# A three-stage encoder layer on eight cores: all cached keys cast in the first stage, buffers of two stages laid over each other, next-stage loads begun inside the stage before

### What is the reference?

```
hn   = rmsnorm(x, g_norm1);  proj = hn @ w_in            # 2048 -> 6144, bf16 products
q, k, v, gb, gc, hc = split(proj)                        # each 1024 wide
q, k = rmsnorm per head (8 heads x 128)
o_attn = stick_breaking(q, concat(cache_k, k), concat(cache_v, v))   # strictly causal
   # z = q.k/sqrt(128);  w[t,s] = sigmoid(z) * prod_{s<j<t} sigmoid(-z_j)
u = gc * hc;  o_conv = gb * conv3_causal(u)
x = x + concat(rmsnorm(o_attn), rmsnorm(o_conv)) @ w_out
h2 = rmsnorm(x, g_norm2)
x = x + (silu(h2 @ w_gate) * (h2 @ w_up)) @ w_down       # 2048 -> 5632 -> 2048
return x, k, v, conv state      (prompt and sample)
```

### What does the change do?

`stage_a` casts all 16 pieces of the cached keys: POOL issues one such DMA ahead of each of its 16 copies into `hblk`, each waiting for the one two before it. `stage_mix` casts none. The buffers `xk` (`xb` in `stage_a`, then `kTh` and `Vh`), `big2` (weights of `stage_a`, then `hTo` and scratch of the convolution, then `w_out` and the FFN's buffers) and `late` serve several stages, and loads of the next stage are issued as their parts come free: the first half head after the norm of block 31, four pieces of convolution weights after the last key product of quarter 0, frames 0 and 1 and the second half head in SP's last steps. The sample block's projections come in the order k, q, v. In `stage_mix` the products of the convolution start at unit 2 instead of 18, `wt` has two buffers instead of three, the sample mask is 128 columns wide and read with a repeat, quarters 1 and 2 of `w_out` are loaded after the convolution. In `stage_tail` the normalised blocks are turned by DMAs on SP's queue from two buffers `hn`; PE's transposes and the copies after them go.

```diff
@@ build
+            big2 = sb("big2", [128, 24576], BF, esM)
+                xk = sb("xk", [128, 8192], BF, esQ)
+                late = sb("late", [128, NOWN], F32, esQ)
+def half_head(xk, other, i):
+    t = xk[:, (1 - i) * 4096:(2 - i) * 4096] if i < 2 else other[:, :]
+    return t[:, 0:2048], t[:, 2048:4096].rearrange("p (b c) -> p b c", c=256)
+TILES = ((0, 390), (390, 390), (780, 324))
+def frames_of(big2, ti):
+    n = TILES[ti][1]
+    return big2[:, ti * 8192:ti * 8192 + 16 * n].rearrange("p (k t) -> p k t", t=n)
+def conv_weights(big, i):
+    return big[:, i * 2048:(i + 1) * 2048].rearrange("p (k n) -> p k n", n=128)
@@ stage_a
-        xb = [sb(f"xb{i}", [128, D], F32, es) for i in range(2)]
+        xb = [xk[:, i * 4096:(i + 1) * 4096].bitcast(F32) for i in range(2)]
+            if bi == SMP:
+                steps += [(bi, kind) for kind in ("k0", "k1", "q0", "q1", "v0", "v1")]
+                def load_head(hf):
+                    k, v = half_head(xk, None, hf)
+                    sp.dma_start_transpose(out=k.unsqueeze(1), in_=d["k_keep"][hf * 2048:(hf + 1) * 2048, 0:128]).then_inc(ahead["kv"][hf], 16)
+                    sp.dma_start(out=v, in_=d["v_keep"][0, :, hf * 8:(hf + 1) * 8, :]).then_inc(ahead["kv"][hf], 16)
+                def load_frames(ti, kind):
+                    T0, n = TILES[ti]
+                    sp.wait_ge(s_mm, use_of[SMP, kind] + 1)
+                    sp.dma_start(out=frames_of(big2, ti), in_=d["h_keep"][:, :, T0:T0 + n]).then_inc(ahead["h"][ti], 16)
...
+                    if bi == SMP:
+                        sp.wait_ge(s_hn, SMP)
+                        load_head(0)
+                        turned(sp, SMP)
+                        sp.dma_start(out=d["h_keep"][:, :, 1040:NCV], in_=hnT[SMP % 3][:, :, :64]).then_inc(s_hs[0], 16)
+                    if bi < NB:
+                        store(bi - 1)
+                sp.wait_ge(s_kn, kn_of[SMP, "k1"])
+                sp.wait_ge(s_z, 1)
+                sp.dma_start_transpose(out=knew[:, :, :64], in_=kbf[SMP % 3][:64, :]).then_inc(s_kT, 16)
+                sp.dma_start(out=d["k_s"][:, :], in_=k32[:64, :]).then_inc(s_ko, 16)
+                load_frames(0, "k1")
+                turn_queries(SMP)
+                for sm, n in ((s_ks[0], 11), (s_ks[1], 11), (s_ks[2], 10), (s_vs[0], 8), (s_vs[1], 8)):
+                    sp.wait_ge(sm, 16 * n)
+                load_head(1)
+                load_frames(1, "v0")
+                sp.wait_ge(s_v, v_of[SMP])
+                sp.dma_start(out=d["v_s"][:, :], in_=v32[:64, :]).then_inc(s_vo, 16)
...
+                        c = 2 * i + m
+                        if c >= 2:
+                            pool.wait_ge(ahead["ck"][m], 16 * i)
+                        pool.dma_start(out=d["ck_keep"][ck_rows[c], :], in_=d["ck"][ck_rows[c], :]).then_inc(ahead["ck"][m], 16)
                         pool.tensor_copy(out=hblk[i % 2]...
+                pool.wait_ge(s_mm, use_of[SMP, "k0"] + 1)
+                for q in range(4):
+                    c0 = 3072 + 1024 * (1, 2, 0)[q % 3] + (q // 3) * 128
+                    pool.dma_start(out=conv_weights(big, q), in_=w_in_v[:, :, c0:c0 + 128]).then_inc(ahead["wc"][q], 16)
@@ stage_mix
-            if it >= 18 and units[it]['h'] is not None:
+            if it >= 2 and units[it]['h'] is not None:
-        wt = [sb(f"wt{i}", [128, 2, 512], BF, es) for i in range(3)]
+        wt = [sb(f"wt{i}", [128, 2, 512], BF, es) for i in range(2)]
-                load_half(0, 0)
-                for ti, (T0, n) in enumerate(tiles):
-                    sp.dma_start(out=hTo[:, :, T0:T0 + n], ...
-                    if ti == 0:
-                        load_half(0, 1)
+                T0, n = tiles[2]
+                sp.dma_start(out=hTo[2], in_=d["h_keep"][:, :, T0:T0 + n]).then_inc(s_h[2], 16)
                 load_half(1, 0)
-                for q in range(4):
-                    load_w(q)
-                cast_keys(0)
-                cast_keys(1)
-                load_values(0)
-                load_values(1)
...
-                        if smp_unit[c] - 28 == it:
-                            cast_keys(c)
+                        if c < 2 and it == 6:
+                            load_values(c)
+                    if it == at_o[23] + 3:
+                        pool.wait_ge(s_csum, 24)
+                        pool.wait_ge(s_mc, 24)
+                        for nn in range(1, 3):
+                            pool.dma_start(out=big2[:, (nn - 1) * 8192:nn * 8192].rearrange("p (k n) -> p k n", n=512),
+                                           in_=w_out_v[:, :, nn * 512:(nn + 1) * 512]).then_inc(s_wo[nn], 16)
-                        if ui >= 3:
-                            dve.wait_ge(s_O, ui - 2)
+                        if ui >= 2:
+                            dve.wait_ge(s_O, ui - 1)
@@ stage_tail
-        hn = sb("hnc", [128, D], BF, es)
+        hn = [sb(f"hnc{i}", [128, D], BF, es) for i in range(2)]
-                sp.wait_ge(s_hn, 9)
+                for m, R in mblocks:
+                    sp.wait_ge(s_hn, m + 1)
+                    sp.dma_start_transpose(out=mix[:, :, m * 128:m * 128 + R], in_=hn[m % 2][:R, :]).then_inc(s_h[m], 16)
-                for nn in range(1, 4):
-                    pool.dma_start(out=wo[nn], ...
+                pool.dma_start(out=wo[3], in_=w_out_v[:, :, 1536:2048]).then_inc(s_wo[3], 16)
-                    if G == 0:
-                        need = max(min(9, (T0 + n + 127) // 128), 7 if c == 1 else 0)
-                        pe.wait_ge(s_hA, need)
-                        pe.wait_ge(s_hD, need)
+                    if G == 0 and f == 0:
+                        for m in range(T0 // 128, min(9, (T0 + n + 127) // 128)):
+                            pe.wait_ge(s_h[m], 16)
-                            transpose_h(m)
-                            move(m)
```

More of the change, by code:

```diff
@@ L174, in stage_a @@
         for bi in range(WAVE, NB):
-            steps += [(bi, kind) for kind in kinds + (("q0", "q1") if queries(bi) else ())]
+            if bi == SMP:
+                steps += [(bi, kind) for kind in ("k0", "k1", "q0", "q1", "v0", "v1")]
+            else:
+                steps += [(bi, kind) for kind in kinds + (("q0", "q1") if queries(bi) else ())]
         for bi, kind in steps:
@@ L222, in load_x, with turn_queries @@
                     sp.dma_start(out=xb[bi % 2][:rows(bi), :], in_=src).then_inc(s_x[bi % 2], 16)
+                def turn_queries(bi):
+                    c0 = (bi // 4) * 128
+                    sp.wait_ge(s_kn, kn_of[bi, "q1"])
+                    sp.dma_start_transpose(out=qT[:, :, c0:c0 + rows(bi)], in_=qbf[:rows(bi), :]).then_inc(s_qT, 16)
                 def store(bi):
@@ L286, in _ @@
                 sp.wait_ge(s_qT, 16 * n_q)
-                for i in range(3):
-                    sp.wait_ge(s_ks[i], 16 * (11 if i < 2 else 10))
                 sp.wait_ge(s_ko, 16 * n_o)
-                sp.wait_ge(s_vo, 16 * n_o)
-                for i2 in range(2):
-                    sp.wait_ge(s_vs[i2], 16 * 8)
-                    sp.wait_ge(s_hs[i2], 16 * (5 if i2 == 0 else 4))
+                sp.wait_ge(s_hs[0], 80)
+                sp.wait_ge(s_hs[1], 64)
             @blk.gpsimd
@@ L302, in _ @@
                                        in_=w_in_v[:, half * 8:(half + 1) * 8, c0:c0 + 512]).then_inc(s_w[i][half], 16)
+                ck_rows = [slice((15 - c) * 256, (16 - c) * 256) for c in range(16)]
                 pool.memset(knew[:], 0.0).then_inc(s_z, 1)
@@ L632, in _ @@
             def _(pool):
+                w_out_v = d["w_out"].rearrange("(kc p) n -> p kc n", p=128)
                 cvv = d["cv"].rearrange("(P p m) n -> P p m n", p=128, m=2)
-                def cast_keys(c):
-                    if c >= 2:
-                        pool.wait_ge(s_ck[c % 2], 16 * (c // 2))
-                    rows = slice((15 - c) * 256, (16 - c) * 256)
-                    pool.dma_start(out=d["ck_keep"][rows, :], in_=d["ck"][rows, :]).then_inc(s_ck[c % 2], 16)
                 def load_values(c):
@@ L697, in _ @@
                             load_w(q)
-                    for c in range(2, 16):
-                        if smp_unit[c] - 28 == it:
-                            cast_keys(c)
-                        if smp_unit[c - 2] + 4 == it:
+                    for c in range(16):
+                        if c < 2 and it == 6:
+                            load_values(c)
+                        if c >= 2 and smp_unit[c - 2] + 4 == it:
                             load_values(c)
@@ L730, in scores @@
                                       start=hh == 0, stop=False)
-                        pe.matmul(pS[b][:, 0, :], lhsT=identb[:, :], rhs=masksb[:, 0:512], start=False, stop=True)
-                        ins = pe.matmul(pS[b][:, 1, :], lhsT=identb[:, :], rhs=masksb[:, 512:1024], start=True, stop=True)
+                        for m in range(2):
```

(10 more changed lines are left out.)

144 lines of the change are left out of this document (54 added, 90 removed).

### What did one profiled run look like?

The page is one execution under the profiler, slowest core; times in us unless marked ns, Lnnn a source line. Parts: engine busy times, 40 slices in busy tenths (PEclk is TensorE's granted clock), DMA queues, the critical chain, the costliest instruction groups (busy, mean ns, idle before and its releaser), DMA issues. The chain is left out here.

```text
span 2363.6 us, 37176 instructions; the slowest of 8 cores (2311.9 to 2363.6 us)
## 1 busy us (share of the span) xinstructions
PE 2100.8 (89%) x12039; PEld 1099.5 (47%) x12039; DVE 1234.0 (52%) x2367; ACT 735.9 (31%) x1956; POOL 200.1 (8%) x221
## 2 busy tenths in 40 slices
PE   4699999999158887788877999999999999999998
PEld 2244444444025444344433455555555555555553
DVE  2144433343147877688843635555555555555556
ACT  2345555454157766576710310000000000000000
POOL 0100000000101121121110010100100000000000
PEclk9899999999579999899988999999999999999999
DMA  9988889884999698689579073463474464364343
GB/s 205 166 205 157 171 167 173 152 161 79 101 133 121 99 117 85 69 116 97 97 166 160 1 112 54 70 92 54 63 98 55 57 101 59 54 97 65 54 72 152
DMA packets 369947, 254.54 MB, mean 108 GB/s; under 512 B 212064, under 2 KB 345568, under 8 KB 364064
## 3 DMA queue, kind: packets, MB, share of 16 engines
q0 software_dynamic: 169888, 119.55, 38.8%
q1 hardware_dynamic: 199872, 132.62, 31.8%
HBM read 297.66 MB, written 47.53 MB: 146 GB/s over the span
## 5 line engine op out<-in xcount | busy, mean ns | idle before, releaser
L1338 DVE TENSOR_TENSOR x<-x,pD 128x512 f32<-128x512 f32 x748 | 457.4, 680 | 1.0 <-PE pD L1232 1.0
L468 PE MATMUL pKV<-wA,hnT 128*128 128x512 bf16 (+1 forms) x1584 | 350.5, 381 | 9.0 <-DMA wA<-w_in 7.9
L1195 PE MATMUL pGU<-mix,big 128*128 128x364 bf16 (+1 forms) x2112 | 346.1, 317 | 0.7 <-DVE big L1329 0.7
L1279 ACT ACTIVATE big<-pGU 128x364 f32<-128x364 f32 x132 | 62.3, 473 | 896.3 <-PE pGU L1195 896.2
L1232 PE MATMUL pD<-big 128*128 128x512 bf16 x1408 | 337.8, 379 | 0.7
L1329 DVE TENSOR_TENSOR big<-pGU,big 128x364 bf16<-128x364 f32 x132 | 70.6, 535 | 466.4 <-PE pGU L1206 462.0
L1195 PEld LDWEIGHTS pGU<-mix,big 128*128 128x128 bf16 x2112 | 204.5, 98 | 138.0 <-issue 9.3
L805 PE MATMUL pX<-hTo,big 128*128 128x390 bf16 (+1 forms) x1152 | 234.6, 323 | 32.9 <-DMA big<-w_in 26.1
L468 PEld LDWEIGHTS pKV<-wA,hnT 128*128 128x128 bf16 (+1 forms) x1584 | 156.1, 99 | 198.5 <-issue 15.1
L1232 PEld LDWEIGHTS pD<-big 128*128 128x128 bf16 x1408 | 127.5, 97 | 174.7 <-issue 77.3
L396 DVE SCALAR_TENSOR_TENSOR kbf<-pKV,rk,gkb 128x128 bf16<-128x128 f32 (+1 forms) x264 | 74.1, 343 | 224.7 <-ACT rk L344 224.2
(11 more groups left out here) (148 smaller groups left out, 2059.8 us busy)
## 6 DMA issues: line engine op xcount, KB each, us to landing
xb<-x_ctx SPq DMA_DIRECT2D x32, 1024.0 KB, 7.5
big<-w_gate POOLq DMA_DIRECT2D x22, 1024.0 KB, 13.2
big<-w_down POOLq DMA_DIRECT2D x22, 1024.0 KB, 8.1
big<-w_in POOLq DMA_DIRECT2D x24, 512.0 KB, 16.5
wu<-w_up POOLq DMA_DIRECT2D x11, 1024.0 KB, 19.6
big<-w_up POOLq DMA_DIRECT2D x11, 1024.0 KB, 19.8
k_keep<-kbf SPq DMA_DIRECT2D x32, 256.0 KB, 7.6
v_keep<-vst SPq DMA_DIRECT2D x16, 512.0 KB, 12.8
```

Of the source, the lines that this page charges most:

```text
L468: ins = pe.matmul(pKV[use % 6][:R, :], lhsT=lhsT, rhs=w[wi][:, kc, :], start=kc == 0, stop=kc == 15)
L1195: ins = pe.matmul(pGt[b][:, :n], lhsT=wg[wi][:, kc, f * 128:(f + 1) * 128], rhs=mix[:, kc, T0:T0 + n], start=kc == 0, stop=kc == 15)
L1338: dve.tensor_tensor(out=xs, in0=xs, in1=pD[c % 4][:, :], op=ALU.add).then_inc(s_x, 1)
```

### How fast was the old version?

| | us |
|---|---|
| median of 3 runs (2366.48 to 2368.36) | 2366.72 |
| profiled execution | 2365.14 |
| its span on the slowest core (core 4) | 2363.6 |
| spans of the 8 cores | 2311.9 to 2363.6 |
| PE busy | 2100.8 (89%) |
| DVE / ACT / POOL busy | 1234.0 / 735.9 / 200.1 |
| DMA moved, mean | 254.54 MB, 108 GB/s |

### What was expected?

PE was taken to bound the stages and DMAs their seams. The terms -7.6, -39.7, -26.1, -3, -20.3, -13.0 and +4 sum to -105.7: 2259.4 against 2365.1, with 1.6 about 2261 us as median; range 2228 to 2305.

### Faster or slower?

The edit saved 3.4% of the run time.

The changed kernel takes 2287.34 us (median of 4), the kernel before, run beside it, 2367.54. The ratio is 0.9656, 95% interval 0.9623 to 0.9689: 3.1 to 3.8% faster. The forecast was 2261, in a range from 2228 to 2305; the time lies in the range, 26 us above the forecast.

The account below looks back on a forecast made before the run.

Parts of the forecast that it names:

- Start of the second stage: Seam between first and second stage: loads issued earlier, TensorE idles 22 us before the first scores; -7.6 us (-27 to +24).
- Rival 2: Seam between stages: SP's last transposing DMA takes 36.59 us again, frames 1 half of 28.47; +31, 2292 us; chance 0.13.
- Second wait for values: Second stage, eighth unit: the second half head has landed by then, so the wait for its values goes; -39.7 us.
- Rest of the second stage: Waits for `w_in`, cached keys and values, 36.1 us: casts leave, other transfers stay, 10 us left; -26.1 us (0 to -36.1).
- the next step: Second stage, convolution started 16 units earlier: late units lose up to 9 us, early ones gain; 0 (-9 to +9).
- Clock restarts: Between attention units of the second stage: three restarts at half clock go with their stalls, 1 us each; -3 us (0 to -6).
- Two buffers `wt`: Second stage: VectorE's product waits for the output two units back, which is covered; 0 (up to +7 us).
- Tail: Wait for `w_out` goes with its restart, -20.3 us; PE's transposes and waits for them go, -13.0 us.
- First stage: Sixteen casts come in, hidden by 13.0 us of margin per transpose except at the start; +4 us (0 to +12.9).
- Rival 1: First stage: casts only move their DMA time, so it grows by 11 to 99 us instead of 4; 2268 to 2356; chance 0.11.
- Rival 4: First stage, 8 cast pairs: transposes beside casts take 36.59 us, each group 23.6 late; slower than before, 2446 us; chance 0.05.
- rivals 2 and 3: The latter, second stage: waits for weights stay at 36.1 us, at other units, with restarts; +29, 2290 us; chance 0.07.

### Why was the prediction right, and where it was not?

On core 4 the changes add up, from the last product of each stretch to the next: first stage +6.6, start of the second -7.8, rest of the second -69.5, tail to the first FFN product -33.8, FFN +3.7, together -100.7.

**Start of the second stage, -7.6.** 22 forecast, 21.84 measured on core 4. The total is right by luck. Of the terms, the long transposing DMA took 7.9 us to issue where 15 were taken, and frames 1 0.6 where 5 were; what fills the rest is the turning of the sample block's queries (until 598.3, TensorE done at 592.9) and the 6.0 of the store of `v_s`, which the forecast left out. It also left out POOL's four loads: on core 4 they end within 0.1 us of SP's list, on the others from 6.3 before it to 0.5 after. Rival 2 (53 us) did not come.

**Second wait for values, -39.7.** Gone on all cores (0 to 2.9). Its cause is shown: 14 to 29 us of it come back with the casts in the second stage, the first two behind the meeting, and with the casts alone moved it falls to 8 to 19 (14 to 45 on the same cores before). What was left then went with the loads begun ahead.

**Rest of the second stage, -26.1 with 10 left.** The size is right (8.4 left on core 4, 0.6 to 9.9 elsewhere), the reason mostly wrong. "The casts leave" does not by itself remove the waits for `w_in`: with all casts back they are 1.5 to 10.2, with the casts gone and the convolution at unit 18 they are 9 to 22. A part the casts do have: moved alone they took 19 to 30 down to 12 to 27, and nine of them back gave 2 to 33. These waits scatter, too, 0 to 19 in three profiles of the same second stage. The greater part the earlier start removes, which the next step had entered at 0 (±9) and which is worth 24 us per core, 5 to 13 of them through `w_out`. Two errors that cancel leave a right sum; only undoing one part at a time showed them.

**Clock restarts, -3.** No run isolates it.

**Two buffers `wt`.** The waits at `wt` on core 4 are 13.9 + 10.5 us now, 15.5 + 8.1 before: nothing, as forecast.

**Tail, -20.3 - 13.0 = -33.3.** -33.8 measured, and both terms hold. A wait for transposes, which the prediction named as a sign of being wrong, shows behind it in the FFN, 2.7 us on core 4 and 1.8 on core 0, none elsewhere; 3 had been allowed for.

**First stage, +4 (0 to +12.9).** This step failed. On core 4 it is +6.6 (592.9 against 586.25), within the bounds, but by another path than the forecast's: TensorE waits for turned blocks as long as before (14.5 against 14.2), and the new wait is for keys, whose store SP issues behind block 4's long transpose. And the later casts are not free. The step set a margin of 13.0, read from one transpose that took 3.8 us beside no cast (216.94 to 220.77), against a cast that lands in 5.7 to 11.2 us. These are the least and the median of the earlier trace rows; half of the casts there land later, up to 67.6. On the late cores the casts' median is 10.8 to 13.6, and core 1's transposes among them land after up to 26.7: the margin is used up. Measured there: +26 to +40. Rival 1 was told for all cores, +11 to +99; in the second profile of the kernel it came true on three cores of eight, one each of three pairs. It drew on the Trainium skill, by which DMAs run on the same 16 DMA engines whichever engine issued them ("DMA: Bandwidth & Descriptors", "Issuing engines are not separate DMA queues"). The doubled casts agree, at 6 to 9 us each. Rival 4, slower than before, took twice the casts, and there only the core mean is slower.

**From core 4 to the kernel.** The forecast took the core that ended last before, and said that faster ones would end near the same time. Core 0, whose waits stand in the earlier trace rows, did, at 2268.7; all ended at 2249 to 2289. In the kernel before, the late core of a pair was late in good part through its waits for values (71.6 on core 4, 46.9 on core 5; 20 to 47 us of the 37 to 44 between neighbours); with these gone, other places decide which is late, and by how much: in the execution profiled first the clock of cores 2 and 3, in the second the first stage. The time is the latest of eight, 23 to 28 above the core mean. That this mean, 2260.6 in the first runs, equals the forecast is chance, since the forecast was made for core 4. It is luck, too, that the time lies in the range: its upper end was drawn for rivals 2 and 3 and the lower end of 1, and what came was a spread between the cores that no term has.

### What carries over to other kernels?

Work out a change on the core that ends last, but forecast the time as the latest of all cores: take the spread of spans from the profile and ask of each wait that goes whether it made that spread, and of each load that is added whether it makes a new one. Do not hold one transfer's margin against another's median: half of them take longer, and delays add up over a stage. Here seven or eleven single casts kept the neighbours together, sixteen in pairs held up three cores of eight by 20 to 36 us, and thirty-two cost all four cores compared 90 or more. When a change has many parts that promise the same gain, undo them singly even if the sum came out right.

### What did the runs show of the hardware that was not expected?

**Neighbours share.** Spans of neighbours (0/1, 2/3, 4/5, 6/7) differ by 41 us in the kernel before, on three chips, and which one is late changes from execution to execution; a pair's mean scatters by 8 to 10 us, a single core's by 22 to 23. So what one core loses its neighbour mostly gains. The Trainium skill says that the two cores of a memory domain share its bandwidth ("HBM Reference", "Specifications (TRN2)"). That cores move against each other in pairs here agrees with it; that these pairs share a domain, and that their transfers compete there rather than elsewhere, no run here shows.

**POOL's end of stage waits for its loads.** 24 to 45 us in the rows of the meeting, until 0.5 to 1.8 us after the last of four loads has landed; on SP, whose loads were still in flight too, the same instruction takes 0.07 us.

**A clock of 0.81 over a whole stretch.** Cores 2 and 3 together were granted 0.81 from about 142 us to 304, right behind their half clock of the start, in one execution of the changed kernel; cores 0 and 1 of the same die kept 1.00 there (0.99 and 1.00 over 140 to 300). The Trainium skill tells of a limiter that takes a whole die to 13/16 ("TensorE: Matmul & The Clock Gate", "Seeing it yourself"). The level agrees, 0.8125 in the trace; that it takes a die does not, here it took a pair of cores.
